# Mean squares from products with a constant matrix, square roots on ScalarE and reciprocals on VectorE

**Trace summary.** The page is one execution under the profiler, slowest core; times in us unless marked ns, Lnnn a source line. Parts: engine busy times, 40 slices in busy tenths (PEclk is TensorE's granted clock), DMA queues, the critical chain, the costliest instruction groups (busy, mean ns, idle before and its releaser), DMA issues.

```text
span 304.5 us, 4285 instructions; the slowest of 8 cores (286.1 to 304.5 us)
## 1 busy us (share of the span) xinstructions
PE 293.7 (96%) x1580; PEld 263.3 (86%) x1580; DVE 229.7 (75%) x371; ACT 153.6 (50%) x232; POOL 9.1 (3%) x23
## 2 busy tenths in 40 slices
PE   6899999999999999999999999999999999999991
PEld 2799999899999999999999998778888888888880
DVE  1579894588868777698785856679999999888713
ACT  2134880433234024330425467859988777777512
POOL 2100002000000000000000000011000000000001
PEclk9999999888888888888888888888889999999997
DMA  7999992082310202002012439799999999999501
GB/s 186 300 332 323 322 340 97 2 243 103 96 43 2 69 1 69 2 0 71 0 69 71 138 122 266 251 288 335 341 346 326 341 306 330 343 339 340 148 2 69
DMA packets 15716, 56.12 MB, mean 184 GB/s; under 512 B 1744, under 2 KB 1872, under 8 KB 15696
## 3 DMA queue, kind: packets, MB, share of 16 engines
q1 hardware_dynamic: 15408, 55.25, 56.1%
q10 hardware_dynamic: 288, 0.60, 0.8%
HBM read 55.32 MB, written 0.52 MB: 183 GB/s over the span
## 4 chain that ended last, share of the span: by engine, by line
PE 94%; DMA 2%; ACT 1%; DVE 1%; POOLq 0%; issue 0%; ACTq 0%; POOL 0%; DVEq 0%
PE ps L1006 26%; PE ps L1154 21%; PE ps L1176 10%; PE ps L968 8%; PE ps L988 8%; PE ps L1023 4%; PE ps L1081 4%; PE ps L1064 4%; PE ps L1044 3%; DMA raw<-weights 2%; PE ps L1060 2%; PE ps L1034 2%; PE ps L1163 1%; PE ps L936 1%; DVE h L897 0%; PE ps L1093 0%
## 5 line engine op out<-in xcount | busy, mean ns | idle before, releaser
L1006 PE MATMUL ps<-ht_hi,early 128*128 128x346 f32 (+1 forms) x288 | 80.1, 354 | 0.0
L1006 PEld LDWEIGHTS ps<-ht_hi,early 128*128 128x128 f32 x288 | 57.7, 218 | 1.1 <-issue 0.7
L1006 PE MATMUL ps<-ht_lo,early 128*128 128x346 f32 (+1 forms) x144 | 50.1, 348 | 0.0
L1154 PE MATMUL ps<-late,h_hi 128*128 128x512 f32 x128 | 41.8, 409 | 0.0
L669 DVE SCALAR_TENSOR_TENSOR conv<-u,par,conv 128x128 f32<-128x128 f32 x120 | 34.1, 346 | 0.5
L1006 PEld LDWEIGHTS ps<-ht_lo,early 128*128 128x128 f32 x144 | 31.6, 219 | 0.0
L1154 PEld LDWEIGHTS ps<-late,h_hi 128*128 128x128 f32 x128 | 25.1, 197 | 5.5 <-issue 0.2
L675 DVE TENSOR_TENSOR late<-raw,late 128x1024 fp32r<-128x1024 f32 x22 | 26.2, 1219 | 4.3 <-ACT late L478 4.0
L675 DVE TENSOR_TENSOR early<-raw,early 128x1024 fp32r<-128x1024 f32 x22 | 26.3, 1218 | 4.0 <-ACT early L478 4.0
L525 ACT ACTIVATE k_hi<-k_f 128x346 fp32r<-128x346 f32 (+1 forms) x12 | 5.8, 494 | 46.1 <-DVE k_f L716 46.0
L968 PE MATMUL ps<-x_own_t,raw 128*128 128x158 f32 (+1 forms) x192 | 25.5, 292 | 2.6 <-DMA raw<-weights 2.3
(11 more groups left out here) (173 smaller groups left out, 527.7 us busy)
## 6 DMA issues: line engine op xcount, KB each, us to landing
raw<-weights SPq DMA_DIRECT2D x55, 512.0 KB, 12.7
raw_v<-weights SPq DMA_DIRECT2D x13, 512.0 KB, 14.8
raw_w<-weights SPq DMA_DIRECT2D x9, 512.0 KB, 15.9
raw_floor<-weights SPq DMA_DIRECT2D x8, 512.0 KB, 16.3
xt_raw<-window_t SPq DMA_DIRECT2D x4, 520.0 KB, 8.7
raw_u<-weights SPq DMA_DIRECT2D x4, 512.0 KB, 14.4
raw_q<-weights SPq DMA_DIRECT2D x4, 512.0 KB, 15.4
xt_keys<-window_t SPq DMA_DIRECT2D x3, 520.0 KB, 12.6
```

What stands on the lines that cost most here:

```text
L1006: last = pe.matmul(ps[:, unit_bank(i), 0:cols], w[s][:, k, :], ht[m][:, k, c0:c0 + cols], start=(k == 0 and s == m == 0), stop=(k == KD - ...
L1154: last = pe.matmul(ps[:, GU_BANKS[f % 3], :], ht2[s][:, 2 * j + k, :], w[m][:, k, :], start=(j == k == 0 and s == m == 0), stop=(j == 3 an ...
```

**Starting point.**

| | before |
|---|---|
| time, 3 runs | 302.87, 303.49, 320.54 us, median 303.49 |
| profiled execution: own time, span of its slowest core (core 3) | 306.25 us, 304.5 us |
| spans of cores 0 to 3, of cores 4 to 7 | 303.0 to 304.5 us, 286.1 to 290.1 us |
| mean granted TensorE clock, cores 0 to 3, cores 4 to 7 | 0.889 to 0.898, 0.987 to 0.998 |
| busy: PE, DVE, ACT, POOL | 293.7, 229.7, 153.6, 9.1 us |
| chain of waits: PE, DMA, ACT, DVE | 94%, 2%, 1%, 1% |

**Computes.**

```python
def _rmsnorm(x, g):
    xf = x.astype(jnp.float32)
    y = xf * lax.rsqrt(jnp.mean(xf * xf, axis=-1, keepdims=True) + EPS)
    return (y * g.astype(jnp.float32)).astype(x.dtype)
...
        hn = _rmsnorm(h, mix_norm_g[i])
        proj = jnp.einsum('bld,dc->blc', hn, w_in[i])
        q, k, v, ca, cg = jnp.split(
            proj, [SB_WIDTH, 2 * SB_WIDTH, 3 * SB_WIDTH, 3 * SB_WIDTH + CONV_CHANNELS], axis=-1)
...
        attn = _stick_breaking_attention(heads(q), heads(k), heads(v)).reshape(b, l, SB_WIDTH)
        conv = _conformer_conv(ca, cg, conv_dw_w[i], conv_dw_b[i], conv_ln_g[i], conv_ln_b[i])
        mixed = jnp.concatenate([attn, conv], axis=-1)
        h = h + jnp.einsum('blc,cd->bld', mixed, w_out[i])
        hn = _rmsnorm(h, ffn_norm_g[i])
        g = jnp.einsum('bld,df->blf', hn, w_gate[i])
        u = jnp.einsum('bld,df->blf', hn, w_up[i])
        h = h + jnp.einsum('blf,fd->bld', jax.nn.silu(g) * u, w_down[i])
    h = _rmsnorm(h, final_norm_g)
```

**Patch.** Before, the squares are added over the 8 slices (by VectorE), summed over the partitions by products whose moving operand is a column of ones (so that a token's sum stands in a partition of its own), scaled on VectorE, raised to the power -0.5 on GpSimd, turned back into rows by TensorE transposes of a broadcast column, and copied out of PSUM by ScalarE. After, the stationary operand is a 128x128 matrix of 1/D and the squares are the moving operand, so that the product gives the mean square of each token in all partitions at once. ScalarE takes the square root with EPS as the bias while it moves the result out of PSUM, and VectorE takes the reciprocal in place. For the own tokens the 8 slices of squares are added in PSUM, by 8 products of 158 columns, half of them ahead of the first convolution piece and half inside it; the reduction on VectorE is gone. For the window, 3 products (16, 512 and 512 columns) take the place of 9 products of one column and 9 transposes, and the first key is moved out only when all three reciprocals are done. Tables are asked for by hand: square root at the start, sigmoid after the own tokens' root, square root after the last square, sigmoid after the last root.

```diff
@@ -165,10 +165,8 @@
             [("raw_q", [P, PIECE], F32)])
         ident = keep("ident", [P, P])
         ones = keep("ones", [P, P])
-        own_sum = keep("own_sum", [P, OWN])
+        eps = keep("eps", [P, 1])
         rstd_own = keep("rstd_own", [P, OWN])
-        own_var = keep("own_var", [P, 2])
-        own_root = keep("own_root", [P, 2])
         junk = keep("junk", [P, D], BF16)
         idle = keep("idle", [P, BANK], BF16)
         par = keep("par", [P, params.shape[1]])
...
@@ -215,9 +213,8 @@
         stored = sem("stored")
         consts, floor_done, idle_ready = sem("consts"), sem("floor_done"), sem("idle_ready")
 
-        squared, summed, sum_ready, x_var, x_root, rb_used, rb_done = sem("squared"), sem("summed"), sem("sum_ready"), sem("x_var"), sem("x_root"), sem("rb_used"), sem("rb_done")
-        own_scaled, own_squared, own_added, own_sums = sem("own_scaled"), sem("own_squared"), sem("own_added"), sem("own_sums")
-        own_vars, own_roots, own_spread, own_rstd = sem("own_vars"), sem("own_roots"), sem("own_spread"), sem("own_rstd")
+        squared, summed, sum_ready, rb_root, rb_done = sem("squared"), sem("summed"), sem("sum_ready"), sem("rb_root"), sem("rb_done")
+        own_scaled, own_squared, own_sums, own_root, own_rstd = sem("own_scaled"), sem("own_squared"), sem("own_sums"), sem("own_root"), sem("own_rstd")
 
         split_hi, lo_dve = sem("split_hi"), sem("lo_dve")
         xt_hi, xt_lo = sem("xt_hi"), sem("xt_lo")
...
@@ -350,10 +347,9 @@
             return (unit_ready, len(UNITS)) if split_slot(n) >= EARLY else None
 
         Z_BANKS, AV_BANK, SUM_BANK, Q_BANKS, OWN_BANK = (2, 3, 4), 7, 7, (4, 7), 5
-        RB_BANKS = (4, 7, 4)
         GU_BANKS, D_BANKS = (2, 3, 4), (0, 1)
         WARM_START, WARM_H = 16, 2
-        RB_GROUPS = [(0, 4), (4, 8), (8, XT)]
+        RB_GROUPS = [(4, 2 * BANK, T), (7, BANK, 2 * BANK), (4, 0, BANK)]
 
         block = ctx.enter_context(nc.Block())
 
...
@@ -406,7 +402,7 @@
         @block.gpsimd
         def _(pool):
             pool.memset(ident[:, :], 0.0).then_inc(consts, 1)
-            pool.memset(ones[:, :], 1.0).then_inc(consts, 1)
+            pool.memset(ones[:, :], 1.0 / D).then_inc(consts, 1)
             pool.memset(v_f[:, T:T + 1], 0.0).then_inc(v_end, 1)
             pool.memset(floor[:, 0:P], 1.0).then_inc(floor_done, 1)
             pool.memset(floor[:, P:T], 0.0).then_inc(floor_done, 1)
...
@@ -419,22 +415,14 @@
                                base=0, pattern=[[-1, P]], channel_multiplier=1).then_inc(floor_done, 1)
 
             pool.memset(half[:, :], -0.5).then_inc(consts, 1)
-            pool.wait_ge(consts, 4)
+            pool.memset(eps[:, :], EPS).then_inc(consts, 1)
+            pool.wait_ge(consts, 5)
 
             def inverse_root(mean_of, scale, rows, n, dst, var_done, root_done):
 
                 pool.tensor_scalar(var[0:rows, n:n + 1], mean_of, scale, EPS, ALU.mult, ALU.add).then_inc(*var_done)
                 pool.wait_ge(var_done[0], root_done[1])
                 pool.tensor_tensor(dst, var[0:rows, n:n + 1], half[0:rows, :], ALU.pow).then_inc(root_done[0], 1)
-
-            pool.wait_ge(own_vars, 2)
-            pool.tensor_tensor(own_root[:, 0:1], own_var[:, 0:1], half[:, :], ALU.pow).then_inc(own_roots, 1)
-            pool.tensor_tensor(own_root[0:HALO, 1:2], own_var[0:HALO, 1:2], half[0:HALO, :], ALU.pow).then_inc(own_roots, 1)
-
-            pool.wait_ge(x_var, 2)
-            pool.tensor_tensor(root[:, 0:XT - 1], var[:, 0:XT - 1], half[:, :].to_broadcast([P, XT - 1]), ALU.pow).then_inc(x_root, 1)
-            r = tile_rows(XT - 1)
-            pool.tensor_tensor(root[0:r, XT - 1:XT], var[0:r, XT - 1:XT], half[0:r, :], ALU.pow).then_inc(x_root, 1)
 
             pool.wait_ge(ln_mean, 1)
             pool.tensor_scalar(var[:, XT + 2:XT + 3], bn2[:, 1:2], 1.0, EPS, ALU.mult, ALU.add).then_inc(ln_root, 1)
...
@@ -464,11 +452,10 @@
                     act.wait_ge(summed, k - 2)
                 act.activation(squares[:, k % 2, :], xt_of(k), ACT.Square).then_inc(squared, 1)
 
-            def spread(group):
-                t0, t1 = RB_GROUPS[group]
-                cols = min(T, t1 * P) - t0 * P
-                act.wait_ge(rb_used, group + 1)
-                act.activation(rstd_b[:, t0 * P:t0 * P + cols], ps[:, RB_BANKS[group], 0:cols], ACT.Copy).then_inc(rb_done, 1)
+            def spread_root(group):
+                bank, c0, c1 = RB_GROUPS[group]
+                act.wait_ge(sum_ready, group + 1)
+                act.activation(rstd_b[:, c0:c1], ps[:, bank, 0:c1 - c0], ACT.Sqrt, bias=eps[:, 0:1]).then_inc(rb_root, 1)
 
             def hi(n):
                 free = split_freed(n)
...
@@ -488,13 +475,15 @@
             act.dma_start(par[:, :], params).then_inc(par_loaded, 16)
             act.dma_start(raw_of(0), weights[0]).then_inc(loaded(0)[0], 16)
             act.wait_ge(idle_ready, 1)
-            act.activation(junk[:, 0:1], idle[:, 0:1], ACT.Sigmoid)
+            act.activation(junk[:, 0:1], idle[:, 0:1], ACT.Sqrt)
             for n in range(2):
                 act.wait_ge(own_loaded[n], 16)
                 ks = slice(n * KD // 2, (n + 1) * KD // 2)
                 act.activation(own_sq[:, ks, :], own_raw[:, ks, :], ACT.Square).then_inc(own_squared, 1)
-            act.wait_ge(own_spread, 1)
-            act.activation(rstd_own[:, :], ps[:, OWN_BANK, 0:OWN], ACT.Copy).then_inc(own_rstd, 1)
+            act.wait_ge(consts, 5)
+            act.wait_ge(own_sums, 1)
+            act.activation(rstd_own[:, :], ps[:, OWN_BANK, 0:OWN], ACT.Sqrt, bias=eps[:, 0:1]).then_inc(own_root, 1)
+            act.activation(junk[:, 0:1], idle[:, 0:1], ACT.Sigmoid)
             def query_hi(n, c0, c1):
                 act.wait_ge(q_scaled, n + 1)
                 act.activation(q_hi[:, c0:c1, :], q_f[:, c0:c1, :], ACT.Copy).then_inc(q_hi_done, 1)
...
@@ -514,8 +503,10 @@
                 window_hi(k)
                 square(k - 1)
             square(KD - 1)
+            act.activation(junk[:, 0:1], idle[:, 0:1], ACT.Sqrt)
             for group in range(len(RB_GROUPS)):
-                spread(group)
+                spread_root(group)
+            act.activation(junk[:, 0:1], idle[:, 0:1], ACT.Sigmoid)
 
             def keys_hi(p, g):
                 c0, n = GROUPS[g]
...
@@ -689,13 +680,8 @@
             own_scale(2, 4)
             dve.wait_ge(own_loaded[1], 16)
             own_scale(4, 8)
-            dve.wait_ge(own_squared, 2)
-            dve.tensor_reduce(out=own_sum[:, :], in_=own_sq[:, :, :].rearrange("p k t -> p t k"), axis=mybir.AxisListType.X,
-                              op=ALU.add).then_inc(own_added, 1)
-            dve.wait_ge(own_sums, 1)
-            dve.tensor_scalar(own_var[:, 0:1], ps[:, SUM_BANK, 0:1], 1.0 / D, EPS, ALU.mult, ALU.add).then_inc(own_vars, 1)
-            dve.tensor_scalar(own_var[0:HALO, 1:2], ps[0:HALO, SUM_BANK, 1:2], 1.0 / D, EPS, ALU.mult, ALU.add).then_inc(own_vars, 1)
-
+            dve.wait_ge(own_root, 1)
+            dve.reciprocal(rstd_own[:, :], rstd_own[:, :]).then_inc(own_rstd, 1)
 
             TAPS_BEFORE = [3, 7, 7, 7, 3, 7, 8, 8, 8, 8, 3, 8, 8, 8, 8, CH * taps] + [0] * 2
 
...
@@ -704,7 +690,7 @@
                 c0, n = GROUPS[g]
                 dve.wait_ge(unit_ready, i + 1)
                 if i < 3:
-                    dve.wait_ge(rb_done, i + 1)
+                    dve.wait_ge(rb_done, len(RB_GROUPS))
                 if p and kind == "v":
                     dve.wait_ge(t_ready, t_count(("vt", p - 1, 2)))
                 dst = k_f if kind == "k" else v_f
...
@@ -796,10 +782,9 @@
                 window_lo(k)
                 add_squares(k - 1)
             add_squares(KD - 1)
-            dve.wait_ge(sum_ready, 1)
-            dve.tensor_scalar(var[:, 0:XT - 1], ps[:, SUM_BANK, 0:XT - 1], 1.0 / D, EPS, ALU.mult, ALU.add).then_inc(x_var, 1)
-            rows = tile_rows(XT - 1)
-            dve.tensor_scalar(var[0:rows, XT - 1:XT], ps[0:rows, SUM_BANK, XT - 1:XT], 1.0 / D, EPS, ALU.mult, ALU.add).then_inc(x_var, 1)
+            for n, (_, c0, c1) in enumerate(RB_GROUPS):
+                dve.wait_ge(rb_root, n + 1)
+                dve.reciprocal(rstd_b[:, c0:c1], rstd_b[:, c0:c1]).then_inc(rb_done, 1)
             for i in range(3):
                 evac(i)
             keys_lo(0, 0)
...
@@ -914,40 +899,24 @@
             pe.wait_ge(idle_ready, 1)
             keep_warm(WARM_START, SUM_BANK)
 
-            def own_token_sums():
-
-                pe.wait_ge(consts, 4)
-                pe.wait_ge(own_added, 1)
-                pe.matmul(ps[:, SUM_BANK, 0:1], own_sum[:, 0:P], ones[:, 0:1], start=True, stop=True)
-                pe.matmul(ps[0:HALO, SUM_BANK, 1:2], own_sum[:, P:OWN], ones[:, 0:1], start=True, stop=True).then_inc(own_sums, 1)
-
-            def spread_own():
-                pe.wait_ge(own_roots, 2)
-                pe.transpose(ps[:, OWN_BANK, 0:P], own_root[:, 0:1].to_broadcast([P, P]), ident[:, :])
```

(41 more changed lines are left out.)

**After the run.** Run time went up by 1.9%.

| | before | after |
|---|---|---|
| time on the first chip, median | 303.18 us (302.62 to 320.54, 4 runs) | 308.97 us (308.5 to 312.64, 4 runs) |
| ratio after to before, first chip | | 1.0193, 95% interval 1.0145 to 1.0241 |
| time on another chip (the third), median | 295.35 us (11 runs) | 297.77 us (6 runs) |
| ratio after to before, third chip | | 1.0115, 95% interval 1.0044 to 1.0185 |
| profiled execution on the first chip: own time, spans of the cores | 306.25 us, 286.1 to 304.5 us | 312.64 us, 303.0 to 310.7 us |

The kernel became slower on both chips. In some executions cores of one die show a mean clock of about 0.89; the ratios leave these out, so that they can differ a little from the quotient of the medians.

What follows compares the result with a forecast made beforehand. TensorE was taken to bound the kernel where the change acts. The own tokens' part, +0.3 us, and the later start of VectorE with TensorE behind it, +1.2 us, together gave 305.0 us, between 301.5 and 307.0.

Steps and rivals of the forecast that it cites:

- The reciprocal takes several passes: Window, VectorE: two reciprocals of 512 columns at 6 to 8 passes, 3.3 to 4.3 us each, held likelier than one pass.
- VectorE starts with the keys at 57.5 to 59.5 us: Window: the keys wait for reciprocals ending then, so VectorE starts 0.5 to 2.5 us later than before.
- TensorE falls behind by as much as VectorE does: Window to scores: TensorE's second scores follow the gates, which follow VectorE; its late start adds +1.2 us.
- one-pass reciprocal: Window: 512 columns take 0.7 us, VectorE starts near 55.6; 1.3 us gained, 0.3 lost, 302.3 us; no separate chance given.
- 6 us would need a changed clock: Whole kernel: over 2% either way needs 6 us, only from a changed clock; chances 0.04 faster, 0.06 slower.
- The sums of the window cost nothing more, and what they replace is worth only its own time: Window, TensorE: 2.0 us for 1040 columns against 2.04 us, nothing changes; transposes and waits around them go, -1.8 us.
- The own tokens' part costs +0.3 us: Early stage: half the sums fit TensorE's weight wait, the rest adds 1.2 us; old sums and transposes go, net +0.3.
- The table loads fall into idle time: Both places, ScalarE: the table loads fall into its idle time; it idles 9.81 us before the copies.

**Why the prediction was wrong.**

The prediction gave 305.0 us with a range of 301.5 to 307.0; the kernel took 308.97 us against 303.18. It had the direction and the place, and missed the size. The time forecast was 1.5 us over the kernel before, and 5.8 us were measured. Three chips were used: the first for that measurement, a second one for the versions with one part changed (kernel before 296.66 us), a third for both kernels once more (297.77 against 295.35 us).

**The main cause of the slower time is the pair of reciprocals of 512 columns on VectorE (6.56 us) together with the clock that TensorE loses in the waits they cause.** With the window's reciprocals taken out the kernel took 291.98 us where the kernel before took 296.66, ratio 0.985; the changed kernel itself measured 1.0115 of the kernel before on another chip of nearly the same speed (295.35 us for the kernel before). The difference is 2.6%, about 7.8 us; the traces give the same, 25.5 us against 17.6 us from the window's sums to the turn of the values (the transposes of the values behind the next projection). With the reciprocals kept and TensorE's two gaps filled with idle products the ratio was 1.0025, so about 0.9%, some 3 us, is the clock. On one chip, with no step between chips, the same comes out: the kernel before with only the window's part of the change had 1.012, against 0.985 and 1.0025. All this is shown on the second and third chip. On the first, some 2.7 of the 5.9 us by which core 3 was late at the turn of the values arose ahead of the window's sums, and their cause stays open (below).

Point by point:

- *The reciprocal takes several passes, 3.3 to 4.3 us for 512 columns.* Right, at the low end: 3.28 us each, 1.14 us for 158 columns. From those two, (3.28 - 1.14) / (512 - 158) is 6.0 ns for a column. A multiply of 348 columns out of PSUM took 0.48 us, 1.4 ns for a column. The Trainium skill, "VectorE: DVE Perf Modes", section "First, the fixed hardware budget", describes the reciprocal as an iterated divide with a repeat count of 8; the trace agrees that it is slower by several times. The size was partly luck: at the 0.7 us that the prediction itself took for one pass over 512 columns, its 6 to 8 passes would be 4.2 to 5.6 us, and the measured 3.28 us are 4.7 such passes. Its time for a one-pass reciprocal, 302.3 us, is also not its own sum: 303.49 - 1.3 + 0.3 is 302.5 us.
- *VectorE starts with the keys at 57.5 to 59.5 us if the sums stay at 49.1.* Right: the first key left 8.7 us after the sums, which would be 57.8 us. The late queries do move up, starting 5.5 us after the sums instead of 6.7 to 8.4.
- *TensorE falls behind by as much as VectorE does, together +1.2 us.* This is the step that failed. It treated a wait as costing its own length, and had no term for the clock behind it. In the changed kernel TensorE idles 1.7 us before the first scores and another 1.1 to 2.0 us, by core, before the second head's, while in the kernel before it goes through both places with hardly a gap. Behind the first or the second of them its granted clock is 0.50, on all eight cores: on core 5 of the third chip the 18 score products take from 62.33 to 68.92 us (3.5 us before), and the 24 products that follow take 6.1 us (3.9 before). Counted from the window's sums, VectorE's first key is 2.5 us late, TensorE is 3.7 us late after the scores and 5.8 us late after the next projection, against a core of the kernel before whose clock had stayed up. With the gaps filled TensorE was 2.5 us late there (22.15 against 19.63 us), as much as VectorE: so the step would have held with the clock at 1.00, and the other 3.3 us are what it left out. On core 3 of the first chip, whose rows the prediction used, the delay from the sums to the turn of the values was 3.2 us (25.1 against 21.9), where the term was 1.2. The prediction said that 6 us would need a changed clock, but no term of its sum had one.
- *The sums of the window cost nothing more, and what they replace is worth only its own time.* The three products took 2.10 us against 2.04 us, so the term itself was right. But the rows on which the sum rested came from a core where the clock was at 0.50 for part of the stretch behind the 18 products of one column: there the next twelve products took 3.02 us and the six behind them 1.84 us, where a core at 1.00 took 2.18 and 1.10 us. This dip is seen on two of eight cores of the kernel before on the first chip and on four of eight on the third, and on no core where the window's three wide products stand in their place, apart from two cores of the first chip that were at 0.81 there for longer. It was not isolated from the other small changes, but it starts right behind those products, before the transposes. Between a core with the dip and one without it lie 1.7 us up to the turn of the values (21.3 and 19.6 us from the sums), and the version without the wide reciprocals is another 2.0 us shorter (17.6 us); this accounts for most of the 1.5% by which that version beat the kernel before, where the prediction's case of a one-pass reciprocal gained 0.3 to 0.4%. It is also why the net loss of the changed kernel on the third chip, 1.15% or 3.4 us, is less than the 5.8 us above: the cores that set the time of the kernel before were those with the dip, and against such a core the changed kernel is 4.2 us late after the next projection.
- *The own tokens' part costs +0.3 us.* Not a loss where no stretch at 0.81 stood: from the first convolution product to the first product of the window the kernel before took 20.46 us on core 0 and the changed one 20.13 us on core 5, both on the third chip. With only the window's part of the change the ratio was 1.012, as much as the whole change had. With only the own tokens' part a single usable execution took 296.22 us, within the times of the kernel before (295.27 to 296.66 us); that leans the same way and shows no more.
- *The table loads fall into idle time.* Right: the load of 1.28 us for the sigmoid ran beside the own tokens' reciprocal, and those for the window beside the last squares' additions and the reciprocals.

What stays open is the first chip, which gave a ratio of 1.0193 where the third gave 1.0115 (the two intervals overlap). The two profiled executions there, core 3: the clock of the kernel before in 40 slices of its span, and where each kernel turns the values, before and then after.

```profile
PEclk9999999888888888888888888888889999999997
```

```profile
71.04 1.22 PE L1034 MATMUL ps<-ident,v_f 128*128 128x128 f32 x8
```

```profile
76.92 1.04 PE L1005 MATMUL ps<-ident,v_f 128*128 128x128 f32 x8
```

The changed kernel is 5.9 us late at this place. Of these, 2.7 us arose ahead of the window's sums (51.78 against 49.11 us) and 3.2 us behind them. Ahead of them the changed kernel was granted 0.81 from 16 to 31 us; on the third chip there was no such stretch, and the way from the first product to the sums was as long as before (40.3 us on core 5 against 40.6 us on core 0). So it is not a length in the program, but whether the change invited the stretch was not settled. Later the two executions differ the other way: the kernel before was held at 0.81 from some 62 to 222 us on core 3, the changed kernel from 200 to 280 us, and core 3 ended after 304.5 us before and 303.0 us after. The spans of these two executions therefore do not tell what the change costs; the kernel before took 306.25 us in its one, outside the 302.62 to 303.49 us of three of its four timed executions, whose clocks are not on record. How much of the 5.8 us on this chip is the change and how much the 0.81 is not known.

**What to carry to other kernels.**

Before moving an inverse root from a narrow column to a full-width row, price the reciprocal by its columns: here 6 ns a column on VectorE, so 1040 columns cost 6.8 us on the engine that the next stage waits for, while the products that spread the mean square were a gain. When a change makes TensorE wait for a microsecond or two, add to the wait the time that the work behind it may lose at a granted clock of 0.50; here that was 3.3 us behind two waits of 1.7 and 1.6 us, and idle products in the gaps won it back. Look at the granted clock of several cores before taking a row as the price of a stage, and at that of both kernels before taking a difference of spans as the price of a change.

**What the runs showed of the hardware that was not expected.**

- TensorE's clock fell while TensorE was busy: behind 18 products of one column (2.0 us) it was at 0.50 for some 3 to 4 us on four of eight cores of the third chip, and on one of them the next twelve products took 3.71 instead of 2.18 us. Those four had been idle for 0.08 to 0.50 us just ahead of the 18 products; a core of the first chip had the dip without any pause. The products of 16 and 512 columns in the same place left the clock at 1.00 on all 32 cores looked at on the second and third chip.
- Two gaps, of 1.7 us and of 1.1 to 2.0 us, some 2 us apart, brought 0.50 on all eight cores, on some already between the two: on the third chip the mean from 60 to 80 us was 0.74 to 0.83, and on the second it was 1.00 on all eight with the gaps filled.
- A reciprocal of 512 columns took 3.28 us on VectorE, one of 158 columns 1.14 us and one of 16 columns 0.25 us.
